# A hybrid attention block on eight cores: 160 blocks of projections turned by DMA transposes from SyncE instead of by TensorE and ScalarE's copies

**Profile.** One profiled execution on the slowest core, in us unless ns is written; L12 is line 12 of the kernel. 1 busy time (PEld: TensorE's weight loads), 2 busy tenths in 40 slices (PEclk: granted clock), 3 DMA queues, 4 the chain that ended last, 5 costly groups with the idle time before them and its releaser, 6 DMA issues.

```text
span 1318.5 us, 28774 instructions; the slowest of 8 cores (1310.2 to 1318.5 us)
## 1 busy us (share of the span) xinstructions
PE 1231.7 (93%) x8691; PEld 676.6 (51%) x8854; DVE 620.7 (47%) x1607; ACT 601.7 (46%) x1110; POOL 233.2 (18%) x562
## 2 busy tenths in 40 slices
PE   2699999989999999898999999999999999999997
PEld 1345556545656556565655544555544444444443
DVE  1435534375654545665352355766633332433334
ACT  3657521256666666676676413546622222112111
POOL 0001000033322212432121102646500010000000
PEclk9889999999999999999999999999999999999999
DMA  7948162800020002101200213003040694443432
GB/s 161 218 139 208 48 114 55 159 14 18 17 49 14 14 9 55 26 14 29 50 2 1 47 36 76 12 3 66 2 128 1 107 149 160 156 164 128 162 127 96
DMA packets 38015, 99.96 MB, mean 76 GB/s; under 512 B 12528, under 2 KB 27248, under 8 KB 28144
## 3 DMA queue, kind: packets, MB, share of 16 engines
q0 software_dynamic: 10992, 36.93, 16.1%
q1 hardware_dynamic: 26880, 61.19, 13.7%
HBM read 118.26 MB, written 16.78 MB: 102 GB/s over the span
## 4 chain that ended last, share of the span: by engine, by line
PE 85%; DVE 6%; DMA 4%; issue 3%; ACT 1%; DVEq 0%; SPq 0%; POOL 0%; ACTq 0%; POOLq 0%
PE bk L888 28%; PE pvt L1040 17%; PE sc L888 17%; PE pvt L974 7%; PE sc L948 6%; PE sc L951 3%; PE bk L898 3%; DMA KV<-x 3%; DMA R<-w_big 1%; PE pvt L913 1%; PE pvt L1018 1%; DVE U L1341 1%; PE pvt L870 1%; DVE ta L1246 1%; DVE QYA L1341 1%
## 5 line engine op out<-in xcount | busy, mean ns | idle before, releaser
L888 PE MATMUL bk<-R,HT 128*128 128x512 bf16 (+1 forms) x1881 | 500.0, 366 | 16.8 <-DMA R<-w_big 6.1
L1182 ACT ACTIVATE px<-sc 128x512 bf16<-128x512 f32 (+4 forms) x576 | 284.6, 500 | 158.8 <-PE sc L951 69.9
L888 PEld LDWEIGHTS bk<-R,HT 128*128 128x128 bf16 x1952 | 179.7, 98 | 160.2 <-issue 28.6
L888 PE MATMUL sc<-R,HT 128*128 128x512 bf16 x841 | 194.6, 382 | 1.4 <-issue 0.2
L974 PE MATMUL pvt<-KV,px 128*128 128x129 bf16 x1648 | 182.9, 221 | 6.8 <-DVE U L1321 3.8
L974 PEld LDWEIGHTS pvt<-KV,px 128*128 128x128 bf16 x1648 | 130.2, 98 | 95.9 <-issue 16.0
L948 PE MATMUL sc<-QYA,KV 128*128 128x512 bf16 (+3 forms) x512 | 166.1, 325 | 3.3 <-ACT px L1182 2.6
L888 PEld LDWEIGHTS sc<-R,HT 128*128 128x128 bf16 x864 | 83.2, 99 | 91.9 <-issue 3.5
L845 POOL TENSOR_SCALAR_AFFINE_SELECT px<-px 128x128 bf16<-128x128 bf16 x256 | 77.9, 307 | 232.3 <-ACT px L1182 228.6
L1246 DVE TENSOR_TENSOR ta<-bk,rt 128x512 f32<-128x512 f32 (+2 forms) x80 | 44.6, 558 | 115.0 <-PE bk L888 106.5
L1040 PE MATMUL pvt<-HT,QYA 128*128 128x512 bf16 x377 | 90.0, 379 | 0.4
(11 more groups left out here) (161 smaller groups left out, 1438.7 us busy)
## 6 DMA issues: line engine op xcount, KB each, us to landing
R<-w_big POOLq DMA_DIRECT2D x20, 1024.0 KB, 13.2
KV<-x SPq DMA_DIRECT2D x19, 1024.0 KB, 6.9
R<-x SPq DMA_DIRECT2D x8, 1024.0 KB, 4.8
out<-KV SPq DMA_DIRECT2D x8, 1024.0 KB, 3.9
out<-R SPq DMA_DIRECT2D x7, 1024.0 KB, 3.8
rt<-ropeA SPq DMA_DIRECT2D x64, 96.0 KB, 2.6
HT<-w_out POOLq DMA_DIRECT2D x6, 1024.0 KB, 12.3
QYA<-x SPq DMA_DIRECT2D x5, 1024.0 KB, 7.0
```

The costliest lines, as they stand in the source:

```text
L888: i = e.matmul(p.BK[b.bank][:, 0:b.w], lhsT=p.HT[:, kc, b.tt * 128:(b.tt + 1) * 128], rhs=w_[:, kc, :], start=(kc == 0), stop=(kc == 15))
L1182: e.activation(out=p.PX[s.f % NPX][0:rows, s.lo:s.hi], in_=p.BK[s.f % 2][0:rows, s.lo:s.hi], func=ACTF.Exp, scale=1.0 / math.sqrt(128.0)). ...
```

**Starting point.**

| | before |
|---|---|
| time, median of 3 runs | 1320.69 us (1319.74 to 1320.89) |
| profiled execution | 1319.9 us, span of the slowest core 1318.5 us |
| cores in it | 1310.2 to 1318.5 us |
| TensorE matmul busy | 1231.7 us, 93% |
| VectorE busy | 620.7 us, 47% |
| ScalarE busy | 601.7 us, 46% |
| GpSimd busy | 233.2 us, 18% |
| DMA moved | 99.96 MB, mean 76 GB/s |
| chain that ended last | TensorE 85%, VectorE 6%, DMA 4%, issue 3%, ScalarE 1% |

**Task.**

```python
# x: (8, 2048, 2048) float32; S = 2048; heads A: 8 of 128 (2 kv), heads B: 16 of 64 (2 kv)
def reference(x, w_in, cmp_k_w1, ..., sinks, w_out, norm_g, final_g):
    h = _rmsnorm(x, norm_g[l])
    proj = h @ w_in[l]
    (qa, kca, vca, ksa, vsa, kwa, vwa, za, ga,
     qb, kb, vb, zb) = jnp.split(proj, offsets, axis=-1)
    qa = _rope(_heads(qa, N_HEADS_A, HEAD_DIM_A)).reshape(B, S, N_KV_A, GROUP_A, HEAD_DIM_A)
    kc = _compress(_rope(_heads(kca, N_KV_A, HEAD_DIM_A)), cmp_k_pos[l], cmp_k_w1[l], cmp_k_w2[l])
    vc = _compress(_heads(vca, N_KV_A, HEAD_DIM_A), cmp_v_pos[l], cmp_v_w1[l], cmp_v_w2[l])
    o_cmp, p_cmp = _compressed_attention(qa, kc, vc)
    sel_idx = _select_blocks(p_cmp, S)                     # 16 blocks of 64 keys
    o_sel = _selected_attention(qa, _rope(ksa), vsa, sel_idx)
    o_win = _banded_attention(qa, _rope(kwa), vwa, 512)
    gates = jax.nn.sigmoid(ga)
    o_a = gates[..., 0:1] * o_cmp + gates[..., 1:2] * o_sel + gates[..., 2:3] * o_win
    y_a = o_a.reshape(B, S, WIDTH_A) * jax.nn.silu(za)
    o_b = _banded_attention(_rope(qb), _rope(kb), vb, 128, sink=sinks[l])
    y_b = o_b.reshape(B, S, WIDTH_B) * jax.nn.silu(zb)
    x = x + jnp.concatenate([y_a, y_b], axis=-1) @ w_out[l]
    return _rmsnorm(x, final_g)
```

**Patch.** The 160 blocks from QA0 on (512 chunks of 128 columns in 128 blocks of four, and 64 in 32 blocks of two) are no longer transposed by TensorE and copied by ScalarE. SyncE waits until VectorE has written KR and issues one DMA from KR to the place of use with `transpose=True`; it is issued when the DMA two blocks earlier is complete, so that at most two are under way. Who reads a turned block waits for its DMA, and VectorE's second writing of a KR buffer waits for the DMA of the block four earlier. Blocks that are woven in take their bank back when VectorE and ScalarE have read it. The DMA issues stand in SyncE's one program, where the rope tables follow them and where x for the output comes after the last of them; before, the first two x tiles had only to wait for attention B. The output projection's first two blocks are no longer put between the last transposes.

```diff
--- before.py
+++ after.py
@@ -119,7 +119,9 @@
 NRT = 6
 LB = 2
 
-TURN_AT = 12
+
+EARLY = (KC_KS_KW, VC_VS_VW)
+N_EARLY = 2 * NT
 
 
 class Blk:
...
@@ -180,10 +181,9 @@
             c["j"] += 1
         b.rd, b.ra, b.kd, b.ka = c["rd"], c["ra"], c["kd"], c["ka"]
 
-        early = bid in (KC_KS_KW, VC_VS_VW)
-        b.tbank = bank if own else 4 if early and b.j % 2 else 7
-        b.tfree = 0 if own else max(0, b.j - 1) if early else b.j
-        if not own:
+        if bid in EARLY:
+            b.tbank = 4 if b.j % 2 else 7
+            b.tfree = max(0, b.j - 1)
             self.turned_in[b.tbank] = c["j"]
         self.blocks.append(b)
         return b
@@ -193,15 +193,12 @@
         b = self.block(bid, tt, BANKS[self.rot % 3])
         self.rot += 1
         self.add("mm", b, 0, 16)
-        if bid != GATES:
+        if bid in EARLY:
             self.held.append(b)
-            if len(self.held) > 2:
-                self.add("kt", self.held.pop(0))
-
-    def turn(self):
-        for b in self.held:
+        elif bid != GATES:
             self.add("kt", b)
-        self.held = []
+        if self.held and (bid not in EARLY or len(self.held) > 2):
+            self.add("kt", self.held.pop(0))
 
 
 Q_SEL = {2: 0, 3: 1}
...
@@ -411,8 +393,6 @@
             o.add("v", s)
     if seg is not None:
         flush()
-
-    o.held.append(done)
     o.rot = 1
 
 
@@ -489,18 +469,28 @@
         o.dense(ZB1, t)
         if t in (4, 8, 12):
             o.add("load", "wo%d" % (t // 4 - 1))
-
-    for m, b in enumerate(o.held):
-        o.add("out", m)
-        o.add("kt", b)
     return o
 
 
 ORDER = plan_order()
 BLOCKS = ORDER.blocks
 NB = len(BLOCKS)
-
-NKT = sum(1 for _it in ORDER.items if _it[0] == "kt")
+BY_J = {b.j: b for b in BLOCKS if b.bid != GATES}
+
+
+def wait_turned(e, p, b):
+
+    for j in range(max(0, b.j - N_EARLY - 1), b.j - N_EARLY + 1):
+        e.wait_ge(p.d_kt[j % 2], 16 * (j // 2 + 1))
+
+
+def wait_kr_free(e, p, b):
+
+    if b.j >= NKR + N_EARLY:
+        wait_turned(e, p, BY_J[b.j - NKR])
+    elif b.j >= NKR:
+        e.wait_ge(p.pe_kt, b.j - NKR + 1)
+
 
 
 def blk_of(bid, tt):
...
@@ -680,6 +671,25 @@
             e.dma_start(out=p.RT[r % NRT][:, 0:96], in_=p.ropeB_d[b.tt]).then_inc(p.d_rt[r % NRT], 16)
         else:
             e.dma_start(out=p.RT[r % NRT][:], in_=p.ropeA_d[b.tt]).then_inc(p.d_rt[r % NRT], 16)
+
+    def turned(b):
+
+        ts_ = slice(b.tt * 128, (b.tt + 1) * 128)
+        j = b.j - N_EARLY
+        if b.bid == K1_V1:
+            dst = p.KA[1][:, :, ts_]
+        elif b.bid == KB_VB:
+            dst = p.KB[:, :, ts_]
+        elif b.bid in (QA0, ZA0):
+            dst = p.QYA[:, 0:4, ts_]
+        elif b.bid in (QA1, ZA1):
+            dst = p.QYA[:, 4:8, ts_]
+        else:
+            dst = p.QB[0 if b.bid in (QB0, ZB0) else 1][:, :, ts_]
+        e.wait_ge(p.dve_kr, b.kd)
+        if j >= 2:
+            e.wait_ge(p.d_kt[j % 2], 16 * (j // 2))
+        e.dma_start(out=dst, in_=p.KR[b.j % NKR][:, 0:128 * CHUNKS[b.bid]], transpose=True).then_inc(p.d_kt[j % 2], 16)
 
     e.dma_start(out=p.IDENT[:], in_=p.ident_d).then_inc(p.d_c1, 16)
     e.dma_start(out=p.GCOL[:], in_=p.gcol_d).then_inc(p.d_c1, 16)
@@ -708,6 +718,8 @@
                     e.dma_start(out=p.VCX[:, k, 129:161], in_=p.overlap_d).then_inc(p.d_ov, 16)
         elif it[0] == "kt":
             b = it[1]
+            if b.bid not in EARLY:
+                turned(b)
             if b.bid in ROPED and b.r + NRT < len(roped):
                 rope_table(b.r + NRT)
         elif it[0] == "attn_a":
...
@@ -989,7 +1002,7 @@
 
         u = s.u
         e.wait_ge(p.act_p, s.f - 1)
-        e.wait_ge(p.act_kt, blk_of((QB0, QB1)[u.i // 4], 2 * u.H + 1).j + 1)
+        wait_turned(e, p, blk_of((QB0, QB1)[u.i // 4], 2 * u.H + 1))
         sc = p.SCB[s.f % 2]
         q = p.QB[u.i // 4][:, u.i % 4, u.H * 256:(u.H + 1) * 256]
         for kt, c0, q0, n in ((2 * u.H - 1, 0, 0, 128), (2 * u.H, 128, 0, 256), (2 * u.H + 1, 384, 128, 128)):
@@ -1025,9 +1038,9 @@
         tt, blk = m // 4, (3, 0, 1, 2)[m % 4]
         if m == 0:
             e.wait_ge(p.dve_pvfree, NU)
-            e.wait_ge(p.act_kt, NKT - 2)
-        if tt == NT - 2 and blk == 3:
-            e.wait_ge(p.act_kt, NKT)
+            wait_turned(e, p, blk_of(ZA1, NT - 1))
+        if blk == 3:
+            wait_turned(e, p, blk_of(ZB1, tt))
         if tt == 0:
             if blk == 3:
                 e.wait_ge(p.d_w[R1], 32 * 7)
@@ -1045,11 +1058,9 @@
         kind = it[0]
         if kind == "prep":
             prep(it[1])
-        elif kind == "out":
-            output(it[1])
         elif kind == "mm":
             matmuls(it[1], it[2], it[3])
-        elif kind == "kt":
+        elif kind == "kt" and it[1].bid in EARLY:
             turn(it[1])
         elif kind == "hid":
             hidden(it[1])
...
@@ -1121,23 +1132,11 @@
         ts_ = slice(b.tt * 128, (b.tt + 1) * 128)
         src = p.BKb[b.tbank]
         e.wait_ge(p.pe_kt, b.j + 1)
-        four = src[:, 0:512].rearrange("p (c t) -> p c t", c=4)
-        if b.bid in (KC_KS_KW, VC_VS_VW):
-            v = 0 if b.bid == KC_KS_KW else 1
-            i = e.copy(out=p.CX[v][:, :, :, b.tt * 8:b.tt * 8 + 8],
-                       in_=src[:, 0:256].rearrange("p (h c m) -> p h m c", h=2, c=8))
-            if v == 0:
-                i = e.copy(out=p.KA[0][:, :, ts_], in_=four[:, 2:4, :])
-        elif b.bid == K1_V1:
-            i = e.copy(out=p.KA[1][:, :, ts_], in_=four[:, 0:2, :])
-        elif b.bid == KB_VB:
-            i = e.copy(out=p.KB[:, :, ts_], in_=four[:, 0:2, :])
-        elif b.bid in (QA0, ZA0):
-            i = e.copy(out=p.QYA[:, 0:4, ts_], in_=four)
-        elif b.bid in (QA1, ZA1):
-            i = e.copy(out=p.QYA[:, 4:8, ts_], in_=four)
-        else:
-            i = e.copy(out=p.QB[0 if b.bid in (QB0, ZB0) else 1][:, :, ts_], in_=four)
+        v = 0 if b.bid == KC_KS_KW else 1
+        i = e.copy(out=p.CX[v][:, :, :, b.tt * 8:b.tt * 8 + 8],
+                   in_=src[:, 0:256].rearrange("p (h c m) -> p h m c", h=2, c=8))
+        if v == 0:
+            i = e.copy(out=p.KA[0][:, :, ts_], in_=src[:, 256:512].rearrange("p (c t) -> p c t", c=2))
         i.then_inc(p.act_kt, 1)
 
     for it in ORDER.items:
...
@@ -1250,8 +1249,7 @@
             e.tensor_copy(out=o, in_=i)
         e.tensor_tensor(out=tb[:, :, hd:d], in0=ps3[:, :, 0:hd], in1=bc_mid(psin, nh), op=ALU.mult).then_inc(p.dve_pm, 1)
         e.wait_ge(p.dve_pm, b.rd)
-        if b.j >= NKR:
-            e.wait_ge(p.pe_kt, b.j - NKR + 1)
+        wait_kr_free(e, p, b)
         for o in outs:
             e.tensor_tensor(out=o, in0=ta, in1=tb, op=ALU.add).then_inc(p.dve_kr, 1)
             n_kr += 1
```

In the weaving function the turns at the twelfth matmul go, and a block is handed to SyncE when its matmuls end:

```diff
@@ -317,49 +314,38 @@
 
 
 
-
     cur = None
-    done = None
     f0 = steps[0].f
     seg = None
     segs = list(segments)
     bank = 2
     search, bias, found = None, None, None
 
-    def turn():
-        nonlocal done
-        if done is not None:
-            o.add("kt", done)
-            done = None
-
     def left_out(u):
 
         free = bank if cur is None else 9 - bank
         o.n_nbt += 1
-        last = o.bank_of.get(free)
-        turned = max(last.j + 1 if last is not None and last.own else 0, o.turned_in.get(free, 0))
-        o.add("nbt", u, free, turned)
+        o.add("nbt", u, free, o.bank_of[free])
         o.nbt_in[free] = o.n_nbt
 
     def piece(n):
-        nonlocal cur, done, bank, search, bias
+        nonlocal cur, bank, search, bias
         while n > 0 and (cur is not None or seg["todo"]):
             if cur is None:
                 for item in seg["before"].get(seg["done"], ()):
                     o.add(*item)
                 bid, tt = seg["todo"].pop(0)
-                cur = [o.block(bid, tt, bank, True), 0]
+                cur = [o.block(bid, tt, bank), 0]
             b, k0 = cur
-            k1 = min(16 if k0 >= TURN_AT else TURN_AT, k0 + n)
+            k1 = min(16, k0 + n)
             o.add("mm", b, k0, k1)
             n -= k1 - k0
             seg["credit"] -= k1 - k0
             cur[1] = k1
-            if k1 == TURN_AT:
-                turn()
             if k1 == 16:
                 seg["done"] += 1
-                cur, done, bank = None, b, 9 - bank
+                cur, bank = None, 9 - bank
+                o.add("kt", b)
                 if search is not None:
                     o.add("topk", search)
                     search = None
```

More of the change, by code:

```diff
@@ L154, in add, with block @@
         self.items.append(item)
-    def block(self, bid, tt, bank, own=False):
+    def block(self, bid, tt, bank):
         c = self.c
         b = Blk()
-        b.bid, b.tt, b.bank, b.w, b.own = bid, tt, bank, WIDTH[bid], own
+        b.bid, b.tt, b.bank, b.w = bid, tt, bank, WIDTH[bid]
         b.prev = self.bank_of.get(bank)
-        b.kt0 = max(b.prev.j + 1 if b.prev is not None and b.prev.own else 0, self.turned_in.get(bank, 0))
+        b.kt0 = self.turned_in.get(bank, 0)
```

(13 more changed lines are left out.)

**Estimate beforehand.** TensorE was taken to set the time where the change acts: 33 us of transposes removed minus 7 us of waits gives 26 us, 1320.7 - 26 = 1294.7, say 1295 us, range 1280 to 1374 us.

**Outcome.** The kernel now needs 0.59% less time.

The changed kernel takes 1314.0 us (median of 7 runs) against 1320.7 us before. 1295 us was predicted. The ratio is 0.9941, 95% interval 0.9929 to 0.9953, so the change brings 6 to 9 us, 8 as a single number. The other five runs lie between 1308.0 and 1316.4 us, and the profiled execution is the fastest of them, 1308.0 us. More spread between cores came with the change: the eight spans are 1287.1 to 1307.0 us, before 1310.2 to 1318.5 us.

What follows compares the result with a forecast made beforehand.

Steps and rivals of the forecast that it cites:

- The gain of 33 us: Transposes off TensorE: 128 blocks of four chunks at 0.23 us, 29.4 us, and 32 of two at 0.115, 3.7 us.
- The step that failed is the 7 us for waits: Taken off the 33 us for transposes and weights holding each other up in the gated stages and late x tiles.
- the 2.3 us landing of a 128 KB load: A plain load on the same queue lands in 2.3 us; a transposed one may take more.
- the DMA engines' 54% share in the gated stages: Gated stages: DMA engines 54% busy with weights, so transposes and weights can hold each other up.
- the four KR buffers bear about 6.9 us a DMA: Four buffers with two DMAs under way bear about 2 x 3.45 = 6.9 us each without delaying TensorE.
- Its rival: Gated stages: transposes take 12.3 us under load, 2.7 us more in each of 32 blocks, 86 us, 1374 us; slower 0.38.
- In attention A I expect no stall: Attention A: with a block about every 9 us, the transposing DMAs cause no stall.
- x lands in 6.9 us and four output blocks cover 13.8 us, so little is lost: Output: x tiles fetched after the last transpose land in 6.9 us, while four blocks of 3.45 us cover 13.8 us.

**Why the prediction was wrong.**

Predicted were 1295 us, 26 us less than before, as 33 us of transposes off TensorE minus 7 us of new waits. Measured was a ratio of 0.9941 to the kernel before, 6 to 9 us less: the forecast direction, but under a third of the size.

**Main cause.** The transposing DMAs are fast alone and very slow beside the weight loads, and TensorE waits for them, straight or behind VectorE. With the weight loads cut to an eighth in both kernels, the change brought 28.5 us (1321.3 to 1292.7 us) and every transpose landed in 2.3 to 4.7 us; with the full loads it brought 8 us, and single transposes took 10 to 25 us. So about 21 us of the gain went to collisions with the weights. The kernel before has the same loads, but waits for none of them in these stages, and cutting them changes its time by a ratio of 1.0002. Between the two changed kernels the stages of the mean core differ most in the output projection (234.9 against 229.4 us) and in attention B (138.4 against 133.5 us), less in the gated stages (128.6 against 127.2) and at the start, but there the slowest cores lose most.

**The gain of 33 us was near in total, in part by luck.** Without weight traffic it was 28.5 us. It was counted as 0.23 us for a block of four transposes, read from starts in the timeline and not from their busy time of 0.39 us. Without weight traffic the stages gave 3.5 us of 3.7 in QA0, 4.0 of 3.7 in QB0, 7.4 of 7.4 in attention B. The stage from attention B's end to the output gave 10.7 where 7.4 were counted: 36 blocks were turned in it and not 32, and a wait of 1.3 to 1.5 us for ScalarE's last copy ahead of the first output block went too. Attention A gave 3.3 us of 11.0 in the mean, so its miss and that surplus partly cancel. On the six cores whose traces have all matmuls, TensorE was there idle for 24.2 us instead of 22.2 and busy for 4.5 us less, not 11: woven between other matmuls the transposes were worth less than in the dense stages. The granted clock explains little of it. With light weight loads, of the cores that kept 1.00 throughout attention A, one took 478.9 us without the change and one 474.7 with it, 4.2 us less. This division of the 3.3 us is a reading of the traces and was not tried by itself.

**The step that failed is the 7 us for waits.** The weight traffic alone took about 21. The 7 us rested on the 2.3 us landing of a 128 KB load and on the DMA engines' 54% share in the gated stages. The landing of the loads was right for a transpose alone (2.4 us) and said nothing of one beside weights: 25.15 us at the start of attention A, 13.4 to 16.4 us in attention B, 10 us at the median where the weights come in at the end of the gated stages. The prediction itself had found that the four KR buffers bear about 6.9 us a DMA. Its rival, that a transpose takes as long under load as a weight load's 12.3 us, had named this mechanism but put it in the wrong place: it priced the gated stages at 86 us lost, while these gained 9.3 us in the mean. Only part of the transposes met weights there, and VectorE had slack: on one core it waited 18.9 us for seven of these DMAs, and TensorE waited for VectorE only 2.9 us. That the three banks between the two are the reason was not tried.

**Attention B was in no term of it.** Its forecast was the full 7.4 us of transposes, and none of the waits that were named lay in it. With full loads it gave 2.5 us in the mean. On all eight cores TensorE stood there once, 2.9 to 5.9 us long and with no VectorE between, for a transpose of the queries of the second half, which landed beside the next weights. With the weight loads cut to an eighth this wait was gone and the stage gave 7.4 us.

**"In attention A I expect no stall" failed at its first 20 us.** Blocks come every 480.8 / 64 = 7.5 us on average, not every 9 as the prediction had it, and the stage begins with the last dense blocks' transposes still under way and with VectorE in order in front of attention's first results. On the slowest core a transpose of 25.15 us stopped VectorE for 8.9 us and TensorE for 10.5 us, after which the granted clock was at half, 1.2 GHz, for a stretch of 10 us and 0.88 in the next. With the 16 blocks of QA0 given back to TensorE, that stop was gone and the kernel took 1308.6 us, ratio 0.9917 against 0.9941 with the change whole: about 3 us less, with intervals that overlap narrowly. The stop itself is shown by the trace, its price in the kernel's time only roughly.

**"x lands in 6.9 us and four output blocks cover 13.8 us, so little is lost" failed.** The x loads stand behind the last transposes in SyncE's program, and these were themselves late: x was asked for 9 to 11 us after the output had begun. With the weight loads cut to an eighth it was 4 us, and the output stage did not grow. With full loads the stage grew by 5.4 us in the mean. With the first two x tiles fetched when attention B was over, as before the change, the stage was back within 0.3 us and the kernel took 1305.9 us, ratio 0.9880. That is 8 us less than with the change whole, of which the stage explains 5.

**The slowest core counts.** Before, the stages of the eight cores agree within about a microsecond and only the start differs (spans within 8.3 us). With the change the spans lie within 19.9 us, the mean core gained 16.4 us and the slowest 11.5 in that execution. The collision at the start of attention A is not spread evenly: it was worst on three of the four cores that were late already (their QA0 starts at 179.3 to 181.5 us, that of the others at 170.3 to 174.8), so it falls on the cores that the metric counts.

**Why so slow beside weights.** A transpose is on average about 493 packets of 240 bytes (78848 more packets for 18.9 MB), a weight load of 1 MB about 314 of 3.4 KB. Plain copies of the same bytes in rows of 256 bytes in place of the transposes also landed in up to 22.6 us beside weights, so the small rows suffice for long landings. The Trainium skill, DMA: Bandwidth & Descriptors, section on queues, rings and completion order, states that a DMA engine serves its queues in turn, a packet from each. As an estimate by that rule, if its packets are those that the profile counts, which no run here shows: the 20 packets per engine of a 1 MB load in 12.4 us are 0.6 us each, and 31 packets of a transpose behind one each are 19 us. The longest landings on the eight cores, 16.8 to 25.1 us, lie around it. The rule alone does not explain what the transposing form adds. The kernel with plain copies took 1303.3 us, by the ratios some 8 us less than with transposes. At the end of QA0 the weight loads of one core landed in 27.6 us beside transposes and 14.6 us beside plain copies, and the DMA engines moved 40 to 64 GB/s on three of the four cores that had weights then, against 186 to 204 with plain copies. Why is open.

**What to carry to other kernels.**

Moving a transpose from a bound TensorE to the DMA engines is worth the time between the starts of its neighbours (0.06 us for 128 columns here), and whether it arrives is decided by what else is on the DMA engines in that stage. Judge a new DMA by its landing beside the heaviest traffic, not by its median: keep such DMAs out of stages in which weights come in, or have more buffers between writer and DMA than the worst landing needs (the second was not tried here). Look also for a reader that waits for the DMA straight, as attention B did. Look also at what stands behind the new issues in the same queue program (here x for the output), and read all cores, as the slowest one counts.

**What the runs showed of the hardware.**

- A DMA transpose of 128 x 512 bf16 from SBUF to SBUF lands in 2.4 to 2.5 us at the median, a plain copy of the same bytes in 2.3 us. The Trainium skill, Advanced Engine Details and Errata, section X-Bar Transpose (TRN2), says that the two are equally fast. The medians agree. Beside weight loads they differ: at the end of QA0 the DMA engines moved 40 to 64 GB/s on three of four cores with transposes, 186 to 204 GB/s with plain copies, and there the measurement decides.
- Beside weight loads that convert float32 to bf16 both can take 10 to 25 us, while such a load of 1024 KB mostly changes little: 12.3 to 13.8 us at the median for the output weights, 13.2 to 12.4 us for the projection's. The exception is the end of QA0, 27.6 us on the slowest core, where it meets transposes.
- SyncE takes 1.19 us to issue a transpose of this size and 0.60 us for a plain copy (medians).
- Transposes of 128 columns show 0.39 us busy for four in the trace and move the next matmul by 0.23 us.
- After TensorE had stood for 10.5 us its granted clock was 0.50, 1.2 GHz, over a stretch of 10 us. With light weight loads attention A took 474.7 us on the one core that kept 1.00 throughout, and 476.0 to 479.0 us on the seven whose clock dropped for short times.
